# The weighted sum of fetched v rows, moved from VectorE to ScalarE and GpSimd

## The edit

VectorE keeps the 32 dots, one every four half tiles, at half tiles 0 to 124. Each fetched v row buffer is scaled in place by ScalarE, at half tiles 134, 137, ... 227, and GpSimd adds it to the sum and then gathers the row three ahead. ScalarE's loop over the middle of the stage is written out. 

```diff
@@ -97,7 +97,8 @@
 ROUTE_AT = {step: (n, t) for n in range(PH) for t, step in enumerate(route_steps(n))}
 GATE_EXP_AT = {route_steps(n)[13] + 1: n for n in range(PH)}
 INDICES_AT = {52: 0, 101: 1, 149: 2, 197: 3}
-DOT_IN_V_AT = {18 * k // 5: k for k in range(2 * N_DOTS)}
+DOT_IN_V_AT = {4 * k: k for k in range(N_DOTS)}
+ROW_SCALED_AT = {134 + 3 * g: g for g in range(N_DOTS)}
 HIDDEN_AT = {at for at, s in DOT_IN_V_AT.items() if s == N_DOTS - 1}.pop() + 1
 BOUNCE_AT = {(route_steps(2 * hp + 1)[15] + 3) // 2 + NRAW: hp for hp in range(PH // 2)}
 
@@ -356,6 +357,7 @@
         repacked = [both(f"repacked{i}") for i in range(PH // 2)]
         rows_found, gathered = both("rows_found"), [both(f"gathered{i}") for i in range(RING)]
         dotted, dots_gelu, dots_weighted = both("dotted"), both("dots_gelu"), both("dots_weighted")
+        row_scaled = both("row_scaled")
         gate_arg, gate_exp, routed = both("gate_arg"), both("gate_exp"), both("routed")
         scattered = [both(f"scattered{b}") for b in range(NB)]
         crossed, summed, gelu_done = both("crossed"), both("summed"), both("gelu_done")
@@ -1219,20 +1221,25 @@
                         act.activation(dots[:], dots[:], ACT.Gelu).then_inc(dots_gelu, 1)
                         act.activation(small[:, 48:49], lay_b[:, 2:3], ACT.Sqrt)
 
-                    unrolled = HIDDEN_AT // BODY + 1
-                    for i in range(unrolled):
+                    def scale_row(g):
+
+                        n = N_DOTS + g
+                        rows = rows_in[n % RING]
+                        if g == 0:
+                            act.wait_ge(dots_weighted, layer + 1)
+                        act.wait_ge(gathered[n % RING], 16 * (layer * len(range(n % RING, 2 * N_DOTS, RING)) + n // RING + 1))
+                        act.activation(rows, rows, ACT.Copy, scale=dots[:, g:g + 1]).then_inc(row_scaled, 1)
+
+                    for i in range(N_V // BODY - 1):
                         for j in range(BODY):
                             second_body(i, j)
                             if i * BODY + j == HIDDEN_AT:
                                 gelu_of_dots()
-                    with act.Fori(unrolled, N_V // BODY - 2) as i:
-                        for j in range(BODY):
-                            second_body(i, j)
-                    for j in range(BODY):
-                        second_body(N_V // BODY - 2, j)
-                        if j == 4:
-                            act.wait_ge(dotted, (layer + 1) * 2 * N_DOTS)
-                            act.activation(y_hi[:], y_sum, ACT.Copy).then_inc(y_hi_done, 1)
+                            if i * BODY + j in ROW_SCALED_AT:
+                                scale_row(ROW_SCALED_AT[i * BODY + j])
+                            if i * BODY + j == N_V - 2 * BODY + 4:
+                                act.wait_ge(dotted, (layer + 1) * 2 * N_DOTS)
+                                act.activation(y_hi[:], y_sum, ACT.Copy).then_inc(y_hi_done, 1)
                     for j in range(BODY):
                         second_body(N_V // BODY - 1, j, last=True)
 
@@ -1309,8 +1316,23 @@
                     scatter_first(7)
                     scatter_second(6)
                     scatter_second(7)
-                    for s in range(2 * N_DOTS):
+
+                    def add_row(g):
+
+                        rows = rows_in[(N_DOTS + g) % RING]
+                        pool.wait_ge(row_scaled, layer * N_DOTS + g + 1)
+                        if g == 0:
+                            pool.tensor_copy(y_sum, rows).then_inc(dotted, 1)
+                        else:
+                            pool.wait_ge(dotted, layer * 2 * N_DOTS + N_DOTS + g)
+                            pool.tensor_tensor(y_sum, rows, y_sum, ALU.add).then_inc(dotted, 1)
+
+                    for s in range(N_DOTS + RING):
                         gather(s)
+                    for g in range(N_DOTS):
+                        add_row(g)
+                        if g + RING < N_DOTS:
+                            gather(N_DOTS + g + RING)
                     if layer + 1 < DEPTH:
                         pool.sem_clear(range(shared[0].num, shared[-1].num + 1))
                         pool.sem_inc(cleared, 1)
@@ -1857,15 +1879,8 @@
 
                         dve.wait_ge(gathered[s % RING], 16 * (layer * len(range(s % RING, 2 * N_DOTS, RING)) + s // RING + 1))
                         rows, g = rows_in[s % RING], s % N_DOTS
-                        if s < N_DOTS:
-                            dve.tensor_tensor_reduce(out=rows, in0=rows, in1=x_rows, scale=1.0, scalar=0.0, op0=ALU.mult, op1=ALU.add,
-                                                     accum_out=dots[:, g:g + 1]).then_inc(dotted, 1)
-                        elif g == 0:
-                            dve.tensor_scalar(y_sum, rows, dots[:, 0:1], None, ALU.mult).then_inc(dotted, 1)
-                        else:
-                            dve.wait_ge(dotted, layer * 2 * N_DOTS + s)
-                            dve.scalar_tensor_tensor(out=y_sum, in0=rows, scalar=dots[:, g:g + 1], in1=y_sum, op0=ALU.mult,
-                                                     op1=ALU.add).then_inc(dotted, 1)
+                        dve.tensor_tensor_reduce(out=rows, in0=rows, in1=x_rows, scale=1.0, scalar=0.0, op0=ALU.mult, op1=ALU.add,
+                                                 accum_out=dots[:, g:g + 1]).then_inc(dotted, 1)
 
                     def weigh_dots():
 
@@ -1932,6 +1947,7 @@
                             if at in DOT_IN_V_AT:
                                 dot(DOT_IN_V_AT[at])
                             if at == N_V - 2 * BODY + 5:
+                                dve.wait_ge(dotted, (layer + 1) * 2 * N_DOTS)
                                 dve.wait_ge(y_hi_done, layer + 1)
                                 dve.tensor_tensor(y_lo[:], y_sum, y_hi[:].bitcast(F32), ALU.subtract).then_inc(y_lo_done, 1)
```

## What the kernel has to compute

```python
h = jnp.einsum('td,tkd->tk', xt, u[et])             # dots with the picked u rows
a = gt * jax.nn.gelu(h, approximate=False)
return jnp.einsum('tk,tkd->td', a, v[et])           # weighted sum of the picked v rows
```

## Baseline

| | before |
|---|---|
| time, median of 3 runs | 3487.7 us (3487.35 to 3488.13) |
| profiled execution, its own time | 3486.86 us |
| span of that profile | 3484.6 us |
| TensorE busy / granted clock | 99% / 0.999 |
| VectorE, ScalarE, GpSimd busy | 75%, 54%, 32% |
| value stage, 1400 to 1500 us: TensorE, VectorE, ScalarE, GpSimd busy | 99.63, 81.56, 45.46, 15.16 us of 100 |
| the same 100 us: DMA | share 0.93, 353 GB/s |

### One profiled run, no edit

One profiled execution on the slowest core, in us unless ns is written; L12 is line 12 of the kernel. 1 busy time (PEld: TensorE's weight loads), 2 busy tenths in 40 slices (PEclk: granted clock), 3 DMA queues, 4 the chain that ended last, 5 costly groups with the idle time before them and its releaser, 6 DMA issues.

```text
span 3484.6 us, 55509 instructions
## 1 busy us (share of the span) xinstructions
PE 3456.3 (99%) x19232; PEld 3151.7 (90%) x19232; DVE 2617.5 (75%) x4216; ACT 1883.1 (54%) x2880; POOL 1122.5 (32%) x621
## 2 busy tenths in 40 slices
PE   9999999999999999999999999999999999999998
PEld 8888999999998888888888889999999988888887
DVE  6766678888657888788787666878786578778887
ACT  5674566565554444444556745565655544444443
POOL 1000037888850111111010000378888411111110
PEclk9999999999999999999999999999999999999999
DMA  8765578888889999999667554888889899999994
GB/s 308 249 228 195 204 248 242 242 232 253 246 272 361 349 357 357 350 356 352 222 238 254 194 199 188 267 242 245 227 260 242 286 355 352 350 358 357 349 345 169
DMA packets 330535, 966.96 MB, mean 277 GB/s; under 512 B 117920, under 2 KB 217888, under 8 KB 229408
## 3 DMA queue, kind: packets, MB, share of 16 engines
q1 hardware_dynamic: 210592, 801.60, 65.8%
q0 software_dynamic: 82944, 134.48, 12.8%
q10 hardware_dynamic: 36864, 29.38, 2.6%
HBM read 897.72 MB, written 65.50 MB: 276 GB/s over the span
## 4 chain that ended last, share of the span: by engine, by line
PE 87%; DVE 6%; ACT 3%; issue 2%; DMA 1%; POOL 0%; SPq 0%; DVEq 0%; ACTq 0%
PE bank L579 24%; PE bank L582 14%; PE bank L832 10%; PE bank L834 10%; PE bank L833 10%; PE bank L595 5%; PE bank L597 5%; PE bank L596 5%; ACT hi L903 2%; DVE arena L1861 2%; DVE arena L1867 2%; PE bank L623 1%; PE bank L636 1%; DMA gelu_scratch<-gelu_out 1%; DMA raw<-w_in 1%
## 5 line engine op out<-in xcount | busy, mean ns | idle before, releaser
L1337 DVE TENSOR_TENSOR lo<-raw,hi 128x1024 fp32r<-128x1024 f32 x1284 | 1572.8, 1229 | 640.3 <-ACT hi L903 634.6
L903 ACT ACTIVATE hi<-raw 128x1024 fp32r<-128x1024 f32 x1284 | 1350.5, 1055 | 1230.3 <-PE bank L834 688.3
L579 PE MATMUL bank<-xhl,hi 128*128 128x448 f32 (+1 forms) x4480 | 982.0, 357 | 1.9 <-DVE gelu_out L1679 1.9
L579 PEld LDWEIGHTS bank<-xhl,hi 128*128 128x128 f32 x4480 | 794.6, 190 | 3.0 <-DVE gelu_out L1679 1.5
L832 PE MATMUL bank<-hi,xhl 128*128 128x512 f32 x2016 | 770.0, 382 | 5.9 <-DVE xhl L1885 1.3
L834 PE MATMUL bank<-hi,xhl 128*128 128x512 f32 x2016 | 764.7, 379 | 0.0
L833 PE MATMUL bank<-lo,xhl 128*128 128x512 f32 x2016 | 764.7, 379 | 0.0
L1270 POOL DMA_INDIRECT gates_scratch<-sel,slots x256 | 510.1, 1993 | 646.0 <-issue 624.0
L582 PEld LDWEIGHTS bank<-xhl,lo 128*128 128x128 f32 x4480 | 609.6, 191 | 10.2
L582 PE MATMUL bank<-xhl,lo 128*128 128x224 f32 (+1 forms) x4480 | 606.8, 273 | 0.0
L832 PEld LDWEIGHTS bank<-hi,xhl 128*128 128x128 f32 x2016 | 381.6, 189 | 78.3 <-DVE xhl L1885 23.9
(11 more groups left out here) (194 smaller groups left out, 2489.5 us busy)
## 6 DMA issues: line engine op xcount, KB each, us to landing
raw<-u_t SPq DMA_DIRECT2D x256, 1024.0 KB, 5.5
raw<-v_t SPq DMA_DIRECT2D x256, 1024.0 KB, 6.6
raw<-w_in SPq DMA_DIRECT2D x76, 1024.0 KB, 6.6
gates_scratch<-arena SPq DMA_DIRECT2D x32, 1024.0 KB, 8.6
raw<-w_out SPq DMA_DIRECT2D x32, 1024.0 KB, 4.9
raw<-wq SPq DMA_DIRECT2D x32, 1024.0 KB, 4.9
gelu_scratch<-gelu_out ACTq DMA_DIRECT2D x256, 112.0 KB
scr<-gelu_scratch SPq DMA_DIRECT2D x256, 112.0 KB, 6.0
```

The source lines that it names most:

```text
L579: pe.matmul(acc[:, 0:2 * width], w, xhl[:, c, :, 0:width].rearrange("p a (b t) -> p a t b", b=NB), start=(c == 0), stop=False)
L903: act.activation(to[:], half, ACT.Copy).then_inc(hi_done, 1)
L1337: dve.tensor_tensor(wide_lo[v][:], half, wide_hi[v][:].bitcast(F32), ALU.subtract).then_inc(lo_done, 1)
```

## Timing with the edit

Slower: a run takes 3.1% more time than it did.

The changed kernel takes 3594.93 us (median of 4 runs, 3591.71 to 3596.49), the kernel before 3487.52 us beside it: ratio 1.0308, 95% interval 1.0292 to 1.0324, slower by 107.4 us. The profiled execution's span is 3592.6 us, at a granted clock of 0.998.

What follows compares the result with a forecast made beforehand. The prediction took TensorE to bound the value stage, so VectorE's removed 73 us per layer gives nothing back and the added ScalarE and GpSimd work fits, barely. The sum is near zero: 3488 us, range 3484 to 3506.

Steps and rivals of the forecast that it cites:

- The sum on the path is near zero: Value stage: VectorE's removed sums give nothing back, added ScalarE scalings and GpSimd adds fit, so the time hardly changes.
- GpSimd's add takes 5.6 to 6.4 us: GpSimd add of 2048 columns, estimated from 1.4 to 1.6 us for 512; with gather issue 7.0 to 7.8 against 7.9 us.
- The strongest way to the other side: Slowed GpSimd adds or gathers make rows 9 us; ScalarE waits, TensorE stalls; about 3530 us; slower by over 0.2%: 0.26.
- TensorE waits about 2 us per layer at most, so a lighter VectorE saves nothing: Value stage, second half: VectorE's lighter load could save only TensorE's waits, about 2 us per layer.
- Scaling fits in ScalarE at about 70%: 32 scalings of about 1.9 us raise ScalarE from 45% to about 70% busy; four split buffers absorb 1.9 us.

## Review

### Why the prediction was wrong

Forecast was 3488 us (3484 to 3506), no change; measured were 3594.9 us.

**The main cause** is the hold between GpSimd and VectorE. While GpSimd adds two operands out of SBUF, a two-input instruction of VectorE stands until the add ends. The side product (GELU times gate of the dense tokens, 0.38 us by itself) took 4.72 us, the split of a half tile of v (1.23 us by itself) 4.74 us. The low part of the side product, which VectorE makes behind them and TensorE loads as the stationary operand of its matmuls, is then late, and TensorE waits. With GpSimd writing zeros for as long as it had been adding, reading nothing, the kernel took 3469.4 us, so the adds cost about 125 us, 2.0 us for each of 62. The net 107 us is this less the 17 to 18 us by which the kernel with zeros is faster than the kernel before.

One wait follows the time of every run, that of TensorE's loads for this low part. Over the whole kernel it is 133.7 us in the changed kernel, 109.3 with the scaling cut to one column, 72.9 with each add in four pieces, 64.0 with every second add left out, 26.0 with the adds on VectorE, 23.9 before the change and 2.9 with the zeros. In the same order the first six times lie 125, 103, 68, 58, 20 and 18 us above that with the zeros, 2 to 5 us less than the waits do.

Point by point:

- *The sum on the path is near zero.* This step failed. Each engine was costed by itself: ScalarE at 70%, GpSimd at 7.0 to 7.8 us a row, VectorE relieved by 2.3 us a row. In fact GpSimd's 4.5 us is VectorE's time as well, and VectorE was given 4.5 us in place of 2.3. The term that the sum lacked is this hold, about 125 us in all.
- *GpSimd's add takes 5.6 to 6.4 us.* Too long: 4.55 us when it found VectorE idle, 4.83 on average. I had scaled it from an addition of 512 columns. The Trainium skill, GPSIMD Engine Reference, section Elementwise — side-by-side cycle accounting, has 4497 ns for this add of 2048 f32 columns; the trace agrees with 4.55 us.
- *The strongest way to the other side, some 3530 us* (twice 25 us on 3488 make 3538). Its direction came true and its mechanism did not. It had GpSimd slowed by VectorE and ScalarE waiting for late rows. GpSimd was hardly slowed (4.83 for 4.55 us), ScalarE waited for no row from 1380 to 1760 us, and gathers landed in 8.0 us where they had taken 8.2. With the zeros, DMA ran at a share of 1.00 and 383 GB/s, and TensorE did not stall. The hold that counts is that of VectorE by GpSimd.
- *TensorE waits about 2 us per layer at most, so a lighter VectorE saves nothing.* Mis-sized. The matmul rows show 1.8 us of the first layer's value stage, the weight loads' rows 48 waits of up to 0.5 us for VectorE, 23.9 us over both layers. In the value stage the kernel before does 914 matmuls in 200 us, the kernel with the zeros 929 and 928 in two such stretches, and it is 17 us faster. The changed kernel has this rate in its first half, the half with a dot every four half tiles. Whether the wider spacing or the dots' places among the half tiles does it was not separated.
- *Scaling fits in ScalarE at about 70%.* Right as to room: with the scaling and the zeros ScalarE was busy for 138 of 200 us and TensorE ran unstalled. Beside the adds it is not free: with the scaling cut to one column the kernel took 3572.75 us, 22 less. Whether by ScalarE's time or by the adds then coming at other half tiles is open.

How one hold becomes 2 us of TensorE was shown from two sides. With every second add left out the kernel took 3527.24 us, 58 us above the one with zeros: 1.9 us for each of 30 adds, though VectorE then had time to spare. So the length of one hold counts, since the low parts are made only shortly ahead: in the changed kernel one was ready at 1510.39 us and TensorE came to it at 1512.64, 2.25 us later, while a held split takes 3.5 us longer than a free one. With each add cut into four pieces it took 3537.0 us, 68 us above, 1.1 us per add: shorter holds halve the loss, and the rest is put down to capacity, VectorE and GpSimd taking turns with VectorE idle for 12 of 200 us. With the same adds on VectorE the kernel took 3489.76 us, as before the change. Its half with the dots was faster (465 matmuls in 100 us for 460) and its half with the adds slower (890 in 200 us for 914).

### What to carry to other kernels

Where VectorE's own work is instructions with two SBUF inputs, as here, an elementwise operation that reads SBUF does not leave it by going to GpSimd: cost it as VectorE's time, at GpSimd's length (here 4.5 us in place of 2.3), and ask what on VectorE can't be late by that much. Work on GpSimd that only writes, or only issues gathers, ran beside it here without such a hold. And before a stage is called bound by TensorE with nothing to gain, read the waits of its weight loads and count its matmuls per stretch, not only its idle time.

### What the hardware showed that was not expected

- Reading with one input on GpSimd holds too: in both layers, beside the first row's copy of 1.89 us on GpSimd, a split on VectorE took 2.05 instead of 1.23 us.
- With the adds cut into pieces of 512 columns the two engines alternated one instruction each: a piece took 1.58 us on average, and a side product 1.10 us in place of 0.38.
- With the zeros TensorE ran unstalled at a DMA share of 1.00 and 383 GB/s.
